# A modulation's gate part computed as VectorE sums in the projection, and a convolution tap on ScalarE

## The edit

The eight gate blocks of sub-layer 0 become rows of the table that VectorE sums over in the projection: 80 blocks, two with the first and three with the second slab of every pair, in convolution and `z` slabs alike. The loads, matmuls, copies, transposes and additions of the gate stage are gone. The convolution's first tap is a scaled copy on ScalarE, issued after the slab's copies out of PSUM and ahead of the next weight split. Tiles are placed anew, and a row's buffer now holds a block for a whole pair.

```diff
-        def act_ada_gate_load(a): ...
-        def pe_ada_gate(e): ...
-        def act_ada_gate(a): ...
-        def vec_ada_gate(v): ...
-        def ada_of(n, z):
-            return (3 * n - QKVB, 3) if z else (2 * n, 2)
+        def ada_of(i, u):
+            return 5 * i + 2 * u, 2 + u
...
             for q in range(k):
-                need(e, ada_used, m - 2 if z else 2 * (n - 2) + q + 1)
+                need(e, ada_used, m + q - 4)
...
     # ScalarE, projection body
+                    if not z:
+                        need(act, pst_rdy, n + 1)
+                        need(act, up_ev, 3 * n + 3)
+                        need(act, v_done, n - 1)
+                        act.activation(CV[u][:, :], UB[u][:, GAP - (GC - 1):GAP - (GC - 1) + T], ACT.Identity, scale=PST[:, u, 0:1]).then_inc(tap_rdy, 1)
                     if not last or u == 0:
                         split_hi(act, n + 2, u)
...
     # VectorE, convolution slab
-                    v.tensor_scalar(CV[u][:, :], src(0), PST[:, u, 0:1], None, ALU.mult).then_inc(vec_ch, 1)
+                    need(v, tap_rdy, n + 1)
                     for j in range(1, GC):
-                        v.wait_ge(vec_ch, n * (GC - 1) + j)
+                        if j > 1:
+                            v.wait_ge(vec_ch, n * (GC - 2) + j - 1)
                         v.scalar_tensor_tensor(CV[u][:, :], src(j), PST[:, u, j:j + 1], CV[u][:, :], ALU.mult, ALU.add)\
                             .then_inc(vec_ch if j < GC - 1 else conv_done, 1)
-                    vec_ada_sums(v, n, u, i, False)
+                    vec_ada_sums(v, u, i)
```

More of the change, by code:

```diff
@@ L167, in phase_memory @@
             return out
-        TB, ADR, U0, U1, CV0, CV1, V0, V1, TAIL, PST = phase_memory(FREE, [
-            ("TB", [128, KB, CW], fp32), ("ADR", [128, 6, SLAB], fp32),
+        TB, = phase_memory(FREE, [("TB", [128, KB, CW], fp32)])
+        TAIL, PST, ADR, APAD, U0, U1, CV0, CV1, V0, V1 = phase_memory(FREE + 8 * D, [
+            ("TAIL", [128, QKVB, 2, 3], fp32), ("PST", [128, 2, GPW], fp32), ("ADR", [128, 6, SLAB], fp32), ("APAD", [128, 784], fp32),
             ("U0", [128, GAP + T], fp32), ("U1", [128, GAP + T], fp32),
             ("CV0", [128, T], fp32), ("CV1", [128, T], fp32),
-            ("V0", [128, T], fp32), ("V1", [128, T], fp32),
-            ("TAIL", [128, QKVB, 2, 3], fp32), ("PST", [128, 2, GPW], fp32)])
+            ("V0", [128, T], fp32), ("V1", [128, T], fp32)])
         CB, = phase_memory(FREE, [("CB", [128, 2, D], fp32)])
@@ L202, in build @@
             ("RS8", [8, T], fp32), ("ROWS", [8, 8, 128], fp32)])
-        ADG0, ADG1, ADGS = phase_memory(FREE + r32(4 * 7 * T) + 4096 + 32, [
-            ("ADG0", [128, KB, 512], fp32), ("ADG1", [128, KB, 512], fp32), ("ADGS", [2, D], fp32)])
-        ADG = [ADG0, ADG1]
         LN_AT = FREE + 4 * KB * CW
@@ L274, in build @@
         ada0_row, ada0_sb = sem("ada0_row"), sem("ada0_sb")
-        ada_ld = [sem(f"ada_ld{n}") for n in range(6)]
+        ada_ld = [sem(f"ada_ld{n}") for n in range(5)]
         ada0_ps, cb_ld, cb_rdy, ada_ch, ada_sum = sem("ada0_ps"), sem("cb_ld"), sem("cb_rdy"), sem("ada_ch"), sem("ada_sum")
@@ L293, in build @@
             "sqc_rdy", "ss_ps", "rs_rdy", "rb_ps", "og_rdy", "oh_rdy", "ol_rdy", "rb_ev"))
-        ln_g, sum_rdy, mean_ps, cen_rdy, lsq_rdy, var_ps, std_rdy, nrl_rdy, x_rdy = (sem(n) for n in (
-            "ln_g", "sum_rdy", "mean_ps", "cen_rdy", "lsq_rdy", "var_ps", "std_rdy", "nrl_rdy", "x_rdy"))
+        sum_rdy, mean_ps, cen_rdy, lsq_rdy, var_ps, std_rdy, nrl_rdy, x_rdy = (sem(n) for n in (
+            "sum_rdy", "mean_ps", "cen_rdy", "lsq_rdy", "var_ps", "std_rdy", "nrl_rdy", "x_rdy"))
         psf_rdy, uf_ev, cf_ch, cf_rdy, sil_rdy, ft_rdy, fh_rdy, fl_rdy, dn_ps, dn_ev, tlf_rdy = (sem(n) for n in (
@@ L306, in build @@
         kq_ld = [sem("kq_ld0"), sem("kq_ld1")]
+        tap_rdy = sem("tap_rdy")
         v_ld, t1k_ps, t1q_ps, t1v_ps, sqk_rdy, sqq_rdy, ssk_rdy, ssq_rdy, rho_rdy, kd_rdy, vb_rdy = (sem(n) for n in (
@@ L682, in vec_ada @@
             v.wait_ge(ada_done, 2)
[L684 to L712, removed]
         def vec_ada_constants(v, s, e):
             v.tensor_scalar(ADA[:, s:e, KB:2 * KB, :], ADA[:, s:e, KB:2 * KB, :], 1.0, 1.0 / ALPHA, ALU.add, ALU.mult).then_inc(ada_done, 1)
-            v.tensor_scalar(ADA[:, s:e, 2 * KB:, :], ADA[:, s:e, 2 * KB:, :], 1.0, None, ALU.add).then_inc(ada_done, 1)
+            v.tensor_scalar(ADA[:, :, 2 * KB:, :], ADA[:, :, 2 * KB:, :], 1.0, None, ALU.add).then_inc(ada_done, 1)
             v.wait_ge(ada_done, 4)
@@ L730, in build, with load_ada, vec_ada_sums @@
         ADA_LGB = 10
-        def ada_of(n, z):
-            return (3 * n - QKVB, 3) if z else (2 * n, 2)
-        def load_ada(e, n, u, z):
-            m, k = ada_of(n, z)
+        def ada_of(i, u):
+            return 5 * i + 2 * u, 2 + u
+        def load_ada(e, i, u):
+            m, k = ada_of(i, u)
             for q in range(k):
-                need(e, ada_used, m - 2 if z else 2 * (n - 2) + q + 1)
-                e.dma_start(ADR[:, 3 * u + q, :], wada[ds(m + q, 1), :, :].rearrange("a p n -> p (a n)")).then_inc(ada_ld[3 * u + q], 16)
-        def vec_ada_sums(v, n, u, i, z):
-            m, k = ada_of(n, z)
+                need(e, ada_used, m + q - 4)
+                e.dma_start(ADR[:, 2 * u + q, :], wada[ds(m + q, 1), :, :].rearrange("a p n -> p (a n)")).then_inc(ada_ld[2 * u + q], 16)
+        def vec_ada_sums(v, u, i):
+            m, k = ada_of(i, u)
             for q in range(k):
-                need(v, ada_ld[3 * u + q], 16 * (i - QKVB // 2) + 16 if q == 2 else 16 * i + 16)
+                need(v, ada_ld[2 * u + q], 16 * i + 16)
                 need(v, cb_rdy, 1)
@@ L755, in vec_ada_sums @@
                         need(v, ada_used, m + q)
-                    ins = v.tensor_tensor_reduce(out=PS[:, B_ADA:B_ADA + 2, :].rearrange("p b c -> p (b c)"), in0=ADR[:, 3 * u + q, :], in1=CB[:, st, :],
+                    ins = v.tensor_tensor_reduce(out=PS[:, B_ADA:B_ADA + 2, :].rearrange("p b c -> p (b c)"), in0=ADR[:, 2 * u + q, :], in1=CB[:, st, :],
                                                  scale=1.0, scalar=0.0, op0=ALU.mult, op1=ALU.add, accum_out=ACC[:, u, q, st:st + 1])
@@ L759, in vec_ada_sums @@
             need(v, ada_used, m + k)
-            v.tensor_tensor(ADA[:, :, :, :].rearrange("p s m c -> p (s m) c")[:, ds(m + ADAM, k), :], ACC[:, u, 0:k, :],
-                            PAR[:, ds(m + P_ADAB + ADAM, k)].unsqueeze(2).to_broadcast([128, k, 2]), ALU.add).then_inc(ada_sum, 1)
+            v.tensor_tensor(ADA[:, :, :, :].rearrange("p s m c -> p (s m) c")[:, ds(m + 2 * KB, k), :], ACC[:, u, 0:k, :],
+                            PAR[:, ds(m + P_ADAB + 2 * KB, k)].unsqueeze(2).to_broadcast([128, k, 2]), ALU.add).then_inc(ada_sum, 1)
         def tb(hs, ch):
@@ L1350, in act_gate @@
             a.dma_start(ROWS[:, :, :], rows).then_inc(c_ld, 16)
-            act_ada_gate_load(a)
             for h in range(HEADS):
@@ L1372, in act_gate @@
             a.activation(HH[:, HEADS - 1, :], OG[:, (HEADS - 1) % 2, :], ACT.Copy).then_inc(oh_rdy, 1)
-            act_ada_gate(a)
         def pe_gate(e):
@@ L1396, in pe_gate @@
                     e.matmul(PS[:, 3 + (3 * h + ch) % 5, 0:cw], ROWS[:, h, :], RS8[:, c0:c0 + cw], start=True, stop=True).then_inc(rb_ps, 1)
-            pe_ada_gate(e)
         def vec_gate(v):
@@ L1412, in vec_gate @@
                                        ALU.mult, ALU.mult).then_inc(og_rdy, 1)
-            vec_ada_gate(v)
         def pool_gate(p):
@@ L2423, in body @@
                     n = 2 * i + u
-                    load_ada(act, n, u, z)
+                    load_ada(act, i, u)
                     for ch, (c0, cw) in enumerate(CHS):
@@ L2538, in _ @@
                     src = lambda j: UB[u][:, GAP - (GC - 1) + j:GAP - (GC - 1) + j + T]
-                    v.tensor_scalar(CV[u][:, :], src(0), PST[:, u, 0:1], None, ALU.mult).then_inc(vec_ch, 1)
+                    need(v, tap_rdy, n + 1)
                     for j in range(1, GC):
-                        v.wait_ge(vec_ch, n * (GC - 1) + j)
+                        if j > 1:
+                            v.wait_ge(vec_ch, n * (GC - 2) + j - 1)
                         v.scalar_tensor_tensor(CV[u][:, :], src(j), PST[:, u, j:j + 1], CV[u][:, :], ALU.mult, ALU.add)\
                             .then_inc(vec_ch if j < GC - 1 else conv_done, 1)
-                    vec_ada_sums(v, n, u, i, False)
+                    vec_ada_sums(v, u, i)
             with v.Fori(QKVB // 2, (QKVB + ZB) // 2) as i:
                 for u in range(2):
-                    vec_ada_sums(v, 2 * i + u, u, i, True)
+                    vec_ada_sums(v, u, i)
             need(v, ada_sum, QKVB + ZB)
@@ L2664, in pack @@
     put(S_MO, cols(A["mla_w_out"][0]))
-    wada0 = np.ascontiguousarray(A["ada_w"][0].reshape(KB, 128, 6, 512).transpose(1, 2, 0, 3))
```

(3 more changed lines are left out.)

## What the kernel has to compute

```python
def ada_terms(c, w, b):
    m = jax.nn.silu(c) @ w + b
    shift, scale, gate = jnp.split(m, 3, axis=-1)
    return shift[:, None], scale[:, None], gate[:, None]

def causal_dwconv(u, hist, w):          # K = 4 taps in the mixer
    full = jnp.concatenate([hist, u], axis=1)
    out = full[:, 0:L] * w[0]
    for j in range(1, K):
        out = out + full[:, j:j + L] * w[j]
    ...

hin = x * (1.0 + scale) + shift
mix = gdn_mixer(hin, ...)   # proj = hin @ w_in; q, k, v = silu(causal_dwconv(proj)); z = silu(proj);
                            # chunked recurrence; o = rms_norm(o) * z; out = o @ w_out
x = layer_norm(ALPHA * x + (1.0 + gate) * mix, ...)
```

## Baseline

| what | value |
|---|---|
| time, median of 3 runs | 3417.93 us (3416.96 to 3420.98) |
| profiled execution: its time, its span | 3419.38 us, 3417.2 us |
| busy share of the span: TensorE, VectorE, ScalarE, GpSimd | 93%, 55%, 31%, 28% |
| 131 to 155 us: TensorE busy, matmuls; VectorE busy | 24.00 of 24 us, 150; 22.61 us |
| 278 to 303 us: TensorE busy, matmuls; VectorE busy | 23.37 of 25 us, 143; 23.59 us |
| one sum (L756), one read of its accumulator, means from 45 to 435 us | 1243 ns, 140 ns |
| first tap in the projection (L2539), mean of 24 | 2573 ns |
| first tap in the feed-forward part (L1674), same shape, mean of 88 | 782 ns |
| gate matmuls on TensorE (L692): first, end of the copies' waits | 973.9 us; 983.4 and 990.3 us |

### Its profile

One profiled execution on the slowest core, in us unless ns is written; L12 is line 12 of the kernel. 1 busy time (PEld: TensorE's weight loads), 2 busy tenths in 40 slices (PEclk: granted clock), 3 DMA queues, 4 the chain that ended last, 5 costly groups with the idle time before them and its releaser, 6 DMA issues. The chain is left out here.

```text
span 3417.2 us, 51854 instructions
## 1 busy us (share of the span) xinstructions
PE 3177.6 (93%) x19337; PEld 2949.3 (86%) x19337; DVE 1889.6 (55%) x2852; ACT 1062.3 (31%) x1961; POOL 942.6 (28%) x673
## 2 busy tenths in 40 slices
PE   5999988999799999999999988989799999999996
PEld 2999978999568999999998776767689999999994
DVE  3999966566233645555456754434336545545555
ACT  1222223444213522222222643333326222222224
POOL 0322215555032422222222212010124322222222
PEclk8999999999779999999999999999999999999998
DMA  4444641110211111111111020000211111111111
GB/s 202 168 167 162 214 146 38 33 38 19 99 57 37 34 47 43 43 46 46 43 43 43 26 72 25 32 26 26 77 37 35 46 48 44 43 43 49 43 37 52
DMA packets 83909, 216.12 MB, mean 63 GB/s; under 512 B 9224, under 2 KB 40712, under 8 KB 82640
## 3 DMA queue, kind: packets, MB, share of 16 engines
q1 hardware_dynamic: 32928, 122.84, 10.4%
q10 hardware_dynamic: 50864, 91.67, 8.1%
HBM read 185.78 MB, written 28.71 MB: 63 GB/s over the span
## 5 line engine op out<-in xcount | busy, mean ns | idle before, releaser
L338 PE MATMUL PS<-HH,WH 128*128 128x354 f32 (+1 forms) x3528 | 1161.4, 329 | 80.3 <-issue 23.2
L342 PE MATMUL PS<-HH,WL 128*128 128x354 f32 (+1 forms) x3528 | 1152.9, 327 | 0.0
L341 PE MATMUL PS<-HL,WH 128*128 128x354 f32 (+1 forms) x3528 | 1152.2, 327 | 0.0
L334 POOL TENSOR_TENSOR WL<-RAW,WH 128x1024 fp32r<-128x1024 f32 x193 | 508.4, 2634 | 1116.1 <-ACT WH L329 1116.1
L338 PEld LDWEIGHTS PS<-HH,WH 128*128 128x128 f32 x3528 | 672.1, 190 | 96.9 <-issue 81.4
L341 PEld LDWEIGHTS PS<-HL,WH 128*128 128x128 f32 x3528 | 672.4, 191 | 2.2
L342 PEld LDWEIGHTS PS<-HH,WL 128*128 128x128 f32 x3528 | 670.6, 190 | 0.0
L1702 DVE SCALAR_TENSOR_TENSOR X<-PS,ADA,X 128x354 f32<-128x354 f32 (+1 forms) x704 | 329.6, 490 | 437.5 <-PE PS L342 436.8
L329 ACT ACTIVATE WH<-RAW 128x1024 fp32r<-128x1024 f32 x199 | 211.0, 1060 | 553.4 <-PE PS L338 553.1
L338 PE MATMUL PS<-FH,WH 128*128 128x354 f32 (+1 forms) x960 | 326.0, 340 | 9.9 <-DVE X L1702 9.8
L1677 DVE SCALAR_TENSOR_TENSOR CF<-UF,PSF,CF 128x1060 f32<-128x1060 f32 x176 | 333.7, 1952 | 0.0
(11 more groups left out here) (289 smaller groups left out, 4063.5 us busy)
## 6 DMA issues: line engine op xcount, KB each, us to landing
RAW<-ws SPq DMA_DIRECT2D x199, 512.0 KB, 3.2
ADR<-wada ACTq DMA_DIRECT2D x72, 512.0 KB, 4.9
scr<-V ACTq DMA_DIRECT2D x32, 530.0 KB, 3.5
AD<-wada SPq DMA_DIRECT2D x4, 2048.0 KB, 23.7
X<-xT SPq DMA_DIRECT2D x1, 4240.0 KB, 17.0
ZL<-scr ACTq DMA_DIRECT2D x8, 530.0 KB, 3.3
scr<-OH ACTq DMA_DIRECT2D x8, 530.0 KB, 2.7
KF<-scr ACTq DMA_DIRECT2D x8, 512.0 KB, 3.9
```

The source lines that it names most:

```text
L334: e.tensor_tensor(WL[u][:, :], RAW[:, u, :], WH[u][:, :].bitcast(fp32), ALU.subtract).then_inc(lo_done, 1)
L338: mm = e.matmul(out, WH[w][:, c:c + 128], mh, start=first, stop=False)
L341: e.matmul(out, WH[w][:, c:c + 128], ml, start=False, stop=False)
L342: return e.matmul(out, WL[w][:, c:c + 128], mh, start=False, stop=last)
```

## A guess before measuring

The prediction took VectorE to be the bound in the projection's convolution slabs. Its terms, 3418 + 19 - 4, made 3433 us, leaned lower to 3431 us, range 3410 to 3442.

## On the chip

Run time stayed within half a per cent, up by 0.21%.

The changed kernel takes 3425.01 us (median of 11 runs, 3422.62 to 3428.40) against 3417.72 us before (11 runs, 3415.44 to 3421.51): 1.0021 times as long, 95% interval 1.0011 to 1.0030. It is a little slower, by 7.3 us.

What follows compares the result with a forecast made beforehand.

Steps and rivals of the forecast that it cites:

- VectorE bounds the convolution slabs: Projection's convolution slabs: VectorE is the bound, so a slab of 72 matmuls takes 12.6 us instead of 11.5.
- The tap's true price is 0.8 us and the shut-out moves: Convolution slabs: removing the 3.00 us first tap saves 0.8 us; GpSimd's 2.2 us shut-out moves to a sum or another tap.
- One block of sums costs 2.6 us a pair: Convolution slabs, VectorE: the added block per pair is two sums with accumulator reads, 2 x 1.32 = 2.6 us.
- 0.6 us a pair because ScalarE's copy comes late and the two slabs of a pair are uneven: Convolution slabs: ScalarE's 1.1 us copy ahead of split and remaining taps, plus two against three blocks, adds an estimated 0.6 us.
- Twelve pairs make +19 us: Projection: the added time per pair of convolution slabs, over twelve pairs, comes to about +19 us.
- The gate stage gives back 6.9 us and loses 2.5 to the clock: Gate stage: dropping 32 matmuls and transposes saves 6.9 us; the clock's rise, now on the dense product, loses 2.5; net -4.4.
- The sum: Whole kernel: 3418 + 19 - 4 = 3433 us, leaned a little lower to 3431 us.
- The strongest way to a faster kernel: Projection: shut-out falls into VectorE's idle time, TensorE bounds, its 15 us of waits go; 3398 us; any faster outcome 0.16.

## Afterwards

### Why the prediction was right, and which term was mis-sized

The main cause of the outcome: in the convolution slabs VectorE is the bound, and the change gives it more to do than it takes away. One more block of sums per pair of slabs costs 2.66 us; the tap that left takes 0.77 us, 0.81 from its start to that of the next instruction, so 1.62 a pair, although it showed 2.57 us in the mean. The rest of the tap's time was a shut-out: GpSimd's weight split, the subtraction that makes the low part of the weights, held VectorE up, and that stays in the pair whichever instruction meets it. A pair went from 25.51 to 26.47 us, the projection ended 13.1 us later, and the shorter gate stage gave back some 4.

- *VectorE bounds the convolution slabs.* Right. With only the gate blocks added and the tap left on VectorE, a pair took 27.98 us and the kernel 3441.9 us (+24.8); with only the tap moved, 24.07 us and 3403.6 us (-13.5). In a pair the two alone nearly add up to the whole (+2.47 and -1.44 make +1.03, against +0.96). In the kernel's time they do not quite (+11.3 against +7.3); those 4 us were not broken down; at the first addition after the output product it is the other way (+8.3 against +10.0).
- *The tap's true price is 0.8 us and the shut-out moves.* Right. With the gate blocks added and the tap back on VectorE it took 0.77 us, while three taps took 5.99 us instead of 4.04 and a sum 3.24 instead of 1.23. With the split cut to an eighth of its columns in the unchanged kernel the same tap fell from 3.00 to 0.77 us, and the kernel took 3399.5 us, 17.6 less; the changed kernel with that split took 3397.0 us, 28 less. The Trainium skill, page "SBUF — State Buffer", section "SBUF: two separate sides", says that VectorE and GpSimd share a pair of SBUF ports under an exclusive lock, held for a whole instruction, and that a VectorE instruction with two SBUF inputs takes part in it against a GpSimd instruction that reads SBUF. The trace agrees: the addition of six columns, both of its inputs in SBUF, took 2.02 us and ended 0.02 us after the split that it had met; a split that started in the middle of a sum took 3.10 us, one that met a tap at its start 2.38. The first tap has one large input, so that sentence does not cover it; that it was held up, the rows and runs above show by themselves.
- *One block of sums costs 2.6 us a pair.* Right: 2.66 us.
- *0.6 us a pair because ScalarE's copy comes late and the two slabs of a pair are uneven.* This is the term that was mis-sized; its net effect was nothing. VectorE does wait for ScalarE's copy, 0.95 us in one slab of each pair, 0.45 more than its idle time there before. But the shut-out fell from 4.13 us a pair (5.75 us of first taps in the unchanged kernel, less 2 x 0.81 for taps that meet nothing) to 3.80 (1.94 more on the other taps, 1.86 on the addition of constants), and the gaps between instructions by 0.20. So: 2.66 - 1.62 + 0.45 - 0.33 - 0.20 = +0.96 us a pair, where 1.6 had been forecast.
- *Twelve pairs make +19 us.* Measured 13.1: the silus of the first and the last convolution slab lie 293.9 us apart before and 305.1 after, 11.2 more, and the first of them comes 1.1 us later, behind the copy. The other 0.8 us are not broken down.
- *The gate stage gives back 6.9 us and loses 2.5 to the clock.* Right. The output product started 0.4 instead of 6.9 us after GpSimd's last half, 6.6 us won. In the unchanged kernel TensorE's granted clock rose under the gate matmuls (0.73 from 973.8 to 983.2 us, 1.00 from there to the output product). In the changed one it was 0.50, the level of 1.2 GHz, from 951 us on, through the gate stage's small matmuls and 10.76 us of an idle TensorE, and it rose only at 1004.3 us: the output product's first 18 matmuls took 5.4 us where 2.9 would do, 2.5 lost. Net 4.1 us, forecast 4.4.
- *The sum.* The terms made 3433 us and the forecast was 3431; no term stands behind the 2 us between, and that they point the right way is luck. 13.1 - 4.1 = 9.0 us, and the first addition after the output product came 10.0 us later, since the gate stage's matmuls for the sums of squares took 1.0 us more (15.6 us from the first to the last before, 16.6 after; the granted clock before was 0.59 in the first 4 us of them and 1.00 behind, after it was 0.50 in the first 4 us and 0.83 in the next 4). At the end of the span 7.6 us are left. The missing 2.4 us lie behind, in stages whose work the change leaves as it was, and are no more than the scatter there: from that addition to the end of the span, the profiled executions of the three kernels with the gate blocks on VectorE took 2419.3, 2419.3 and 2422.1 us, those of the three without 2420.8, 2420.8 and 2421.7.
- *The strongest way to a faster kernel*, that the shut-out falls into idle time of VectorE, TensorE becomes the bound and 15 us of its waits go (3398 us; the list shows 12.4 us of waits from 106 to 400 us, not 15): it did not happen by itself, since VectorE's idle time, 0.95 us a pair, lay ahead of the taps, and the split came 1.0 us after it. With the split cut to an eighth the changed kernel took 3397.0 us, and TensorE waited for nothing from 106 to 400 us.

### What to carry to other kernels

The time that an instruction shows may be another engine's: before moving one away, find the same operation on the same shape where nothing runs beside it (here 0.78 us in the feed-forward part against 2.57 us in the projection), and count only that as saved. Where one engine is the bound of a loop, write its own work per round, what leaves and what comes, and set it against the round of the next engine (here 26.47 us for VectorE against about 23 us for TensorE, whose 150 matmuls took 24 us where a pair has 144). Two changes that came as one here had opposite signs; the moved tap alone is worth 13.5 us.

### What the runs showed of the hardware that had not been expected

- The shut-out finds even the smallest instruction: 128 x 6 numbers took 2.02 us instead of 0.16. GpSimd's 128 x 3 copy likewise showed 1.23 us in one slab of a pair and 0.18 us in the other, with VectorE's taps running beside it.
- In the changed kernel TensorE's clock fell in the middle of the projection, after a wait of 2.05 us at a slab's start: granted clock 0.58 from 189 to 192.5 us, matmuls of 0.50 us instead of 0.33. First TensorE's row of the timeline at that slab's start:

```profile
187.15 0.43 PE L335 MATMUL PS<-HH,WH 128*128 128x354 f32 x1 [2.05 <-POOL WL L331]
```

  Then the windows behind it (TensorE, its weight loads, VectorE, ScalarE and GpSimd, each busy us and instructions; then clock, DMA share, GB/s):

```profile
189.00:192.50 3.50, 3.50 (x15) 3.50 (x14) 3.43 (x6) 1.09 (x1) 0.00 (x0) 0.58 0.53 210
192.50:196.00 3.50, 3.50 (x24) 3.50 (x23) 3.40 (x7) 3.26 (x6) 0.34 (x1) 1.00 1.00 295
```

  It cost nothing: the pair with the dip took 26.47 us on VectorE, the next one, without, 26.48. TensorE waited 2.05 to 2.10 us six times from 106 to 400 us. Behind three of these waits the clock fell (0.68 or 0.69 in the 5.5 us or so from 187.15, 266.6 and 372.5 us), behind the other three it stayed at 1.00 (from 240.1, 319.6 and 346.0 us); what decides it was not tried.
- ScalarE's scaled copy takes 1.18 us in the mean, its silu on the same shape 1.09. The Trainium skill, page "ScalarE: Activation LUTs", section "What ACT_TABLE_LOAD costs", says that each operand of one number per partition adds about 93 ns; the 92 ns between the two groups' means agree with it.
